# An adaLN group summed on VectorE, with its neighbours put in another order

### What does this kernel compute?

```python
sh_m, sc_m, g_m, sh_f, sc_f, g_f = split(silu(c) @ w_mod + b_mod, 6)      # w_mod 1024 x 6144
csh_m, csc_m, ... = split(silu(c_ctx) @ w_mod + b_mod, 6)
z = modulate(rms_norm(x), sh_m, sc_m) @ w_in       # and for ctx with the c_ctx terms
# S5 | differential attention | MLA on the columns of z, gelu and a gate on S5
x = x + g_m * (concat(...) @ w_out)
h = modulate(rms_norm(x), sh_f, sc_f)              # then top-1 group, top-2 expert MoE
x = x + g_f * moe(h);  out = rms_norm(x)
```

### Which lines change?

VectorE sums group 1: for each of the eight 128-row halves it multiplies the weights by that half's column of `silu(c)` and adds them up in a 128x2048 tile. TensorE then sums over the partitions with four products against a tile of ones. A slot of group 1 is now freed by VectorE. Group 2's first piece moves up to stand right behind the last v tile, which itself moves ahead of the S5 gate; later pieces and turns shift with it. Four more constant products are issued beside group 0. Two semaphores are merged (`ident` into `consts`), and ScalarE and VectorE take the group's turns at the new places.

```diff
+        mod_acc = MP[:, 1024:3072]
-        ztiles += [("v", t) for t in range(5)] + [("uq", 2), ("uq", 3), ("uq", 4), ("g", 0), ("g", 1), ("v", 5), ("uq", 5)]
+        ztiles += [("v", t) for t in range(5)] + [("uq", 2), ("uq", 3), ("uq", 4), ("v", 5), ("g", 0), ("g", 1), ("uq", 5)]
...
+        def mod_count(g, r):
+            return r + 1 if g == 0 else KD // 2 + 1 + r + (r > 0)
...
-            return sem("mod_used"), KD // 2 * what[1] + what[2] + 1
+            if what[1] == 1:
+                return sem("mod_sum"), what[2] + 1
+            return sem("mod_used"), mod_count(what[1], what[2])
...
             mod_rows(0, 1, 6)
-            pe.wait_ge(sem("consts"), 1)
-            warm(2, 1)
+            pe.wait_ge(sem("consts"), 2)
+            warm(4, 1)
             mod_rows(0, 2, 6)
...
             turn_mod(0, 7)
-            warm(3, 1)
+            warm(5, 1)
...
             pe.wait_ge(sem("yacc"), 4)
-            mod_rows(1, 0, 6)
             project("v", 2)
             turn_tile(("m", 4))
-            mod_rows(1, 1, 6)
             project("v", 3)
             turn_tile(("m", 5))
-            mod_rows(1, 2, 6)
             project("v", 4)
-            mod_rows(1, 3, 6)
             project("uq", 2)
             project("uq", 3)
+            project("uq", 4)
+            project("v", 5)
+            mod_rows(2, 0, 7)
             turn_tile(("uq", 2))
-            project("uq", 4)
             turn_tile(("uq", 3))
-            mod_rows(2, 0, 7)
-            turn_mod(1, 6)
             gated()
             turn_rope()
-            project("v", 5)
+            pe.wait_ge(sem("mod_sum"), KD // 2)
+            for j in range(4):
+                ins = mm(PS[32 * j:32 * j + 32, 3072:3584], ones[:, 0:32], mod_acc[:, 512 * j:512 * j + 512],
+                         start=True, stop=True)
+            ins.then_inc(sem("mod_used"), 1)
+            project("uq", 5)
+            turn_tile(("uq", 4))
             mod_rows(2, 1, 7)
-            turn_tile(("uq", 4))
-            project("uq", 5)
+            turn_mod(1, 6)
             project_latent("kn", 0)
             project_latent("kn", 1)
             turn_tile(("uq", 5))
...
             project_latent("nv", 0)
+            project_latent("nv", 1)
             mod_rows(2, 3, 7)
-            project_latent("nv", 1)
             project_latent("nv", 2)
             turn_mod(2, 7)
...
+            def mod_sum(r):
+                n = at[("mod", 1, r)]
+                dve.wait_ge(sem(f"ring_in{slot_of[n]}"), 16 * sum(slot_of[m] == slot_of[n] for m in range(n + 1)))
+                for kk in range(2):
+                    k = 2 * r + kk
+                    st.settle()
+                    if k == 0:
+                        st(ts(mod_acc, mslot(n)[:, kk], silu_c[:, k, 0:1], None, ALU.mult))
+                    elif kk == 0:
+                        st(stt(mod_acc, mslot(n)[:, kk], silu_c[:, k, 0:1], mod_acc, ALU.mult, ALU.add))
+                    else:
+                        stt(mod_acc, mslot(n)[:, kk], silu_c[:, k, 0:1], mod_acc, ALU.mult, ALU.add).then_inc(sem("mod_sum"), 1)
+                dve.wait_ge(sem("mod_sum"), r + 1)
...
             evacuate(("v", 1))
+            mod_sum(0)
             evacuate(("v", 2))
             dve.wait_ge(sem("y_in"), 32)
...
             tt(yt1, yt1, YT, ALU.mult).then_inc(sem("gelu_in"), 1)
+            mod_sum(1)
             evacuate(("v", 3))
+            mod_sum(2)
             evacuate(("v", 4))
...
             cp(sml[:, 511:512], epsb[:, :]).then_inc(sem("qr"), 1)
+            mod_sum(3)
             evacuate(("uq", 4))
-            mod_cols(1, (6, 2), 6, "modc")
+            evacuate(("v", 5))
             dve.wait_ge(sem("yg"), 1)
...
-            evacuate(("v", 5))
             evacuate(("uq", 5))
+            mod_cols(1, (6, 2), 6, "modc")
```

More of the change, by code:

```diff
@@ L500, in _ @@
             pool.affine_select(out=ident, in_=ident, compare_op=ALU.not_equal, fill=1.0, base=0,
-                               pattern=[[-1, P]], channel_multiplier=1).then_inc(sem("ident"), 1)
+                               pattern=[[-1, P]], channel_multiplier=1).then_inc(sem("consts"), 1)
             st(pool.affine_select(out=tri, in_=ones, compare_op=ALU.is_gt, fill=0.0, base=0,
@@ L575, in _ @@
                 pool.dma_start(YT[:, h], y_d[h * P:(h + 1) * P]).then_inc(sem("y_in"), 16)
-            pool.wait_ge(sem("mod_used"), KD // 2 * 3)
+            pool.wait_ge(sem("mod_used"), mod_count(2, KD // 2 - 1))
             pool.memset(zeros, 0.0).then_inc(sem("pairs"), 1)
@@ L651, in _ @@
             mm, tr = pe.matmul, pe.transpose
-            pe.wait_ge(sem("ident"), 1)
+            pe.wait_ge(sem("consts"), 1)
             pe.wait_ge(sem("c_in"), 32)
@@ L1371, in _ @@
             small(rows[R_AIM:R_AIM + 16], a["s5_a_im"][0].rearrange("d (q g) p -> (d q) (g p)", g=2), "rows_in")
-            act.wait_ge(sem("consts"), 1)
+            act.wait_ge(sem("consts"), 2)
             ajk = Chain(act, "act_steps")
@@ L1383, in mod_copy @@
             def mod_copy(g, b):
-                act.wait_ge(sem("mod_used"), KD // 2 * (g + 1))
+                act.wait_ge(sem("mod_used"), (mod_count(0, 3), mod_count(2, 0) + 1, mod_count(2, 3))[g])
                 A(modrow_of[g], bank(b), ACT.Copy).then_inc(sem("modrow"), 1)
@@ L1515, in _ @@
             A(yt1, yt1, ACT.Tanh, scale=math.sqrt(2.0 / math.pi)).then_inc(sem("tanh"), 1)
-            mod_copy(1, 6)
             turn_out(("uq", 2))
@@ L1524, in _ @@
             turn_out(("kr", 0))
+            mod_copy(1, 6)
             turn_out(("uq", 4))
@@ L1718, in _ @@
                cols[:, 0:16].rearrange("p (v k) -> p k v", v=2), ALU.mult).then_inc(sem("silu_c"), 1)
-            dve.wait_ge(sem("consts"), 1)
+            dve.wait_ge(sem("consts"), 2)
             st(cp(pos_f[:, :, :], pos_i[:, :, :]))
```

### What did one profiled run look like?

One profiled execution on the slowest core, in us unless ns is written; L12 is line 12 of the kernel. 1 busy time (PEld: TensorE's weight loads), 2 busy tenths in 40 slices (PEclk: granted clock), 3 DMA queues, 4 the chain that ended last, 5 costly groups with the idle time before them and its releaser, 6 DMA issues.

```text
span 968.7 us, 12907 instructions
## 1 busy us (share of the span) xinstructions
PE 874.5 (90%) x4509; PEld 439.2 (45%) x4509; DVE 429.9 (44%) x1119; ACT 249.3 (26%) x569; POOL 138.0 (14%) x363
## 2 busy tenths in 40 slices
PE   4999999999989999999999999999999967768885
PEld 1665546644445554545734444444444433323232
DVE  4596888543587756124862222222231321212126
ACT  4701023102257654203221111111121211111022
POOL 1411002020010000000001222212121232212112
PEclk9999999999999999999999999999999998897998
DMA  9961204356610243042989999999999999999994
GB/s 342 362 201 34 87 1 123 105 176 236 266 62 1 105 164 124 1 161 81 401 343 398 412 419 419 420 420 420 420 420 420 419 418 419 419 417 419 418 376 188
DMA packets 56309, 267.24 MB, mean 276 GB/s; under 512 B 10773, under 2 KB 17229, under 8 KB 29392
## 3 DMA queue, kind: packets, MB, share of 16 engines
q1 hardware_dynamic: 44576, 250.24, 64.3%
q0 software_dynamic: 11520, 16.46, 6.2%
q10 hardware_dynamic: 176, 0.05, 0.0%
HBM read 264.61 MB, written 25.16 MB: 299 GB/s over the span
## 4 chain that ended last, share of the span: by engine, by line
PE 45%; issue 37%; POOL 5%; DMA 4%; DVE 4%; ACT 2%; POOLq 1%; SPq 1%; DVEq 0%; ACTq 0%
PE PS L799 14%; PE PS L1055 6%; PE PS L981 4%; POOL held L610 2%; PE PS L988 2%; PE PS L723 2%; PE PS L1018 2%; DMA BIG<-in_w_mod 2%; PE PS L668 2%; POOL BIG L619 2%; DMA BIG<-pair_d 1%; PE PS L1027 1%; PE PS L1202 1%; PE PS L690 1%; DMA pair_d<-QKV,sidx 1%
## 5 line engine op out<-in xcount | busy, mean ns | idle before, releaser
L799 PE MATMUL PS<-BIG 128*128 128x512 f32 (+2 forms) x352 | 139.9, 553 | 0.0
L799 PEld LDWEIGHTS PS<-BIG 128*128 128x128 f32 x352 | 64.1, 190 | 68.2 <-issue 67.8
L1280 PE MATMUL PS<-BIG,GM 128*64 128x512 f32 x320 | 76.5, 622 | 8.1 <-DMA BIG<-in_moe_w 8.1
L1255 PE MATMUL PS<-S5Z,QKV 128*128 128x512 f32 x192 | 83.4, 592 | 0.0
L610 POOL TENSOR_TENSOR held<-held 1x1 f32<-1x1 f32 x141 | 25.8, 183 | 299.9 <-PE PS L1228 168.1
L2538 DVE TENSOR_TENSOR QKV<-PS,QKV 64x512 f32<-64x512 f32 x48 | 33.0, 688 | 77.8 <-PE PS L1280 54.8
L1244 PE MATMUL PS<-BIG,QKV 128*32 128x256 f32 x768 | 49.1, 407 | 14.4 <-DMA BIG<-in_moe_w 14.4
L1252 PE MATMUL PS<-BIG,QKV 128*64 128x512 f32 x256 | 57.1, 596 | 2.9 <-DMA BIG<-in_moe_w 2.8
L1055 PE MATMUL PS<-BIG 128*128 128x512 f32 x128 | 56.1, 595 | 0.0
L1255 PEld LDWEIGHTS PS<-S5Z,QKV 128*128 128x128 f32 x192 | 36.1, 190 | 43.0 <-issue 43.0
L1633 ACT ACTIVATE QKV<-PS,fcp 128x128 f32<-128x128 f32 x120 | 45.2, 457 | 32.5 <-PE PS L1228 32.5
(11 more groups left out here) (555 smaller groups left out, 1224.7 us busy)
## 6 DMA issues: line engine op xcount, KB each, us to landing
BIG<-in_moe_w SPq DMA_DIRECT2D x84, 1024.0 KB, 22.5
BIG<-in_moe_w SPq DMA_DIRECT2D x21, 2048.0 KB, 26.1
S5Z<-in_moe_w SPq DMA_DIRECT2D x40, 1024.0 KB, 20.2
BIG<-in_w_mod SPq DMA_DIRECT2D x11, 2048.0 KB, 7.7
S5Z<-in_moe_w SPq DMA_DIRECT2D x10, 2048.0 KB, 24.9
BIG<-in_w_in SPq DMA_DIRECT2D x3, 2048.0 KB, 17.7
QKV<-in_x SPq DMA_DIRECT2D x8, 512.0 KB, 8.7
BIG<-in_w_out SPq DMA_DIRECT2D x2, 2048.0 KB, 15.8
```

The costliest lines, as they stand in the source:

```text
L799: ins = mm(dst[:, c0:width], hT[:, k, tok], wslot(n, width)[:, k, c0:width], start=(k == 0), stop=(k == KD - 1))
L1255: ins = mm(bank(2 + m), hgT[:, k, :], w13(side)[:, m, k, :], start=(k == 0), stop=(k == KD - 1))
L1280: ins = mm(PS[64 * n:64 * n + 64, 2560:3072], hidT[:, k % 2, 64 * (k // 2):64 * (k // 2) + 64], w2s(side)[:, k, 512 * n:512 * (n + 1)], st ...
```

### How long did it take before?

| what | value |
|---|---|
| median of 3 runs | 973.57 us (971.86 to 976.62) |
| the profiled execution's own time | 971.14 us |
| its span in the profile | 968.7 us |
| TensorE busy | 874.5 us, 90% |
| VectorE busy | 429.9 us, 44% |
| ScalarE busy | 249.3 us, 26% |
| mean granted TensorE clock | 0.971 of full |
| busy from 200 to 260 us: TensorE, VectorE | 59.2 us, 24.1 us |

### Did it help?

Run time went down by 0.83%.

| | before | after |
|---|---|---|
| median | 973.35 us (970.34 to 976.62, 6 runs) | 964.61 us (963.53 to 968.04, 6 runs) |
| the profiled execution's own time | 971.14 us | 965.01 us |
| its span | 968.7 us | 963.1 us |
| TensorE, VectorE busy | 874.5, 429.9 us | 871.3, 447.1 us |

The kernel became faster: ratio 0.9917, 95% interval 0.9897 to 0.9938, which is 6.0 to 10.0 us. The forecast was 967.3 us, within 963.0 to 971.8 us.

What follows compares the result with a forecast made beforehand. TensorE was taken to bound the stretch from the second group's first product to the first score product; 7.4 us out, 0.9 back, 0.2 for waits leave 6.3 us gained, forecasting 967.3 us, range 963.0 to 971.8 us.

Steps and rivals of the forecast that it cites:

- 7.4 out: Between the v tiles and first score product: the second group's four pieces leave TensorE's queue, 7.4 us.
- 0.9 back: Same stretch: four 512-column products, half a piece, come back to TensorE, 0.9 us.
- 0.2 for waits: Same stretch: TensorE's waits for the fourth sum and the third group's first two pieces, taken as 0.2 us.
- VectorE's room: Between the v tiles: eight 128x2048 passes, some 20 us, fit VectorE's long waits; fourth sum ends near 238 us.
- The order: From v tiles to score products: the new order was walked through for when sums and loads are ready; no separate gain.
- The loads: Third group: first piece can start loading near 227 us, lands 7.7 us later, wanted near 236; second as close.
- The slower way: Second and third groups: late sums free ring slots late, two 7.7 us landings stand open; 982.5 us, slower chance 0.06.
- I count nothing: At the front: four more constant products, 3.4 us, stand where TensorE waits anyway (8.4 and 2.1 us); counted as nothing.

### Why the range held, and what the prediction's sum missed

**The main cause: 7.4 us of products left TensorE in a stage that TensorE bounds.** The forecast said that TensorE is the limit from the v tiles (the projection's last tiles) to the first score product and that the second group's four pieces, of 1.86 us each, leave it. With all of the change kept, and as many products of the same shape put back at the old places, the kernel took 973.12 us, 1.0003 of the kernel before (0.9989 to 1.0017), where the changed kernel takes 964.61; the stage between these two points went from 56.9 to 65.7 us. So it is TensorE's time, and not the freed slots or the new places of the loads.

**The size in the stage.** From the transposes ahead of v tile 2 to the first score product the kernel before took 63.9 us in two traces of two, the changed one 56.9, 57.1 and 56.9 us. The forecast had 6.3 us less: 7.4 out, 0.9 back for the four products with ones that finish VectorE's sum, 0.2 for waits. Those four took 1.0 us. New waits were 0.63 us for ScalarE and 0.39 us for the fourth piece of the third group; two old ones of 0.40 us for VectorE went. That makes 7.4 - 1.0 - 1.0 + 0.8 = 6.2 us. The other 0.8 us came from switches between kinds of work, a term that the forecast didn't have, by the starts on TensorE's timeline: without a piece between, the turn (the transposes) of an m tile takes 0.32 in place of 0.42 us and each of the three v tiles 6.9 in place of 7.0 to 7.1 us, some 0.7 us together.

**VectorE's room.** Forecast: about 20 us of passes, about 5 us a piece, that fit behind the v tiles, the fourth sum ending near 238 us and asked for near 243 us. Measured: 17.7 us, the end at 237.3, the products with ones at 242.64. The forecast took a pass with scalar and tensor on 2048 columns as at most 2.7 us, in proportion to 768 columns in 1.02 us; that was 15% above the 2.35 us measured. The 1280 columns between the two took 1.33 us, at which rate 768 take 0.80: some 0.2 us of the short pass doesn't grow with its columns.

**The order, which the forecast walked through but gave no price.** It is worth most of the gain, though only together with the sum. With the sums on VectorE and the old order and old constant products at the front the kernel took 972.08 us, 0.9986 of before (0.9968 to 1.0004): the first turn of a uq tile then comes too soon for VectorE, TensorE stands 3.40 us where it stood 0.40, and goes on at the lower clock, which costs 1.5 us more in the records behind. Only 1.0 us of the 3.0 us is VectorE's delay by the sums; 1.9 us is the time of the fourth piece, which had covered VectorE's usual work there. With the new order, the new constant products and TensorE's own sums the kernel took 972.4 us, 0.9995 (0.9979 to 1.0010). In the stage, one trace each, the sum alone brought 2.5 us, the order alone cost 2.4 us, and both together brought 7.0 us. The uq projections and the last v tile, 11 us of work that waits for nothing that VectorE makes late, now stand between v tile 4 and the first turn that waits for VectorE.

**The loads.** The forecast feared that TensorE would wait for the first two pieces of the third group. They came in time (the first was issued at 226.70 us, where the forecast had 227); the third or fourth was late, by 0.4 to 0.6 us in three traces of the changed kernel and by up to 1.34 us with the sums and the order of the change and the old constant products. The slower way, 982.5 us by two landings of 7.7 us for which TensorE would stand, did not come.

**The step that missed: "I count nothing" for the constant products at the front.** Four more products of constants, 2.6 us, stand beside the first group. The reasoning was that they only fill waits, and in the first pair of traces they did: the input projection's first tile started at 35.73 and 35.81 us. But one trace of before hid what those waits can do. In three of five traces with the old front (2 and 3 constant products in place of 4 and 5) that tile, behind a wait of 1.95 us, ran at the lower clock, its 16 records in 5.38 us in place of 3.69, with a granted clock of 0.66 from 35 to 40 us in one of them. With the new front the wait is 0.66 to 0.76 us, and none of six traces shows it. 1.7 us in three of five would be 1.0 us on average. The times agree with that, not more: the kernel before with the new front alone has a mean of 972.1 us over 12 runs against 972.9 over 70 of the kernel before; the changed kernel with the old front 966.9 over 14 against 965.2 over 18. Each single ratio's interval is too wide to show 0.1%, and three of five against none of six are few, so that the front pays is made likely by the traces' clock and the means, and not shown.

**The sum as it turned out.** 7.0 us of the stage and about 1 us of the front make 8.0 us; the means of all these runs lie 972.9 - 965.2 = 7.7 us apart, which is within the interval of the first comparison (6.0 to 10.0 us). The 8.7 us of that comparison lie above it, which can be chance. The 964.61 us lie inside the range and below the 967.3 us forecast: the switches, which the sum lacked, and what it had at nothing at the front both point that way. In the first pair of traces the lead passes on to the end: 5.66 us at the first score product and 5.6 us in the span, for that execution of the changed kernel had entered the stage 1.3 us late. Not every execution keeps its lead: from the first score product to the end of the span two traces of the kernel before took 702.8 and 702.9 us, and three of the changed kernel 702.9, 703.9 and 706.6 us. Why is open, and so the 8.0 us are no proof that nothing else changed.

### What carries over to other kernels?

In a stage where one engine is busy without a gap, moving its products to an engine with long waits can be worth about their time (here 7.0 us in the stage for 7.4 us of products), if the work behind them is put in an order in which nothing asks for the busier helper too soon; with the old order 2.5 us were left. Find where the helper's next result is first wanted, and put work there that doesn't need it. What leaves may also have covered other work of the helper. Price a wait of TensorE by what runs behind it too: a wait of 3.40 us cost 1.5 us more in the records after it. And one trace doesn't show what happens in other executions of the same kernel: the second trace of the kernel before had the slow tile at the front that the first didn't have.

### What was not expected of the hardware?

A wait of TensorE of only 1.95 us, behind constant products, can be followed by records at the lower clock, 5.38 us in place of 3.69, in some executions of one and the same kernel and not in others (seen in three traces of five); with the wait at 0.66 to 0.76 us it was not seen in six. The same held for a wait of 2.46 us for a load, after which a piece's 16 records took 3.39 in place of 1.92 us in one trace. The length of one wait doesn't settle it: at another place, behind waits of 1.13 and 0.58 us, the first trace of the changed kernel also went on at the lower clock (0.66 from 160 to 165 us), and the second, behind the same waits, did not:

```profile
160.15 2.61 PE L854 MATMUL PS<-S5Z 128*64 128x96 f32 x32 [0.58 <-ACT S5Z L1477]
```

```profile
159.98 1.54 PE L854 MATMUL PS<-S5Z 128*64 128x96 f32 x32 [0.58 <-ACT S5Z L1477]
```

That is most of the 1.3 us by which the first trace of the changed kernel entered the stage late.

The eight products of a piece, 32 columns of the array each, take 1.92 us in all; the 16 records of a v tile, each of 512 columns too but over the whole array, take 7.03 us, 3.7 times as long. So the products of a piece, whose outputs lie in four different stretches of 32 partitions, run beside one another. The Trainium skill, page "TensorE: Matmul & The Clock Gate", Part 3, section "The mechanism", says that products on different tiles of the array run at the same time, and the trace agrees, with that factor of 3.7 for four tiles.
